# Moving a row-statistics broadcast ahead in TensorE's order, and pairing two PSUM banks for the attention values

## The chip, the cores and the metric

The kernel runs on one core of one Trainium2 chip. The metric is the device time in microseconds of one execution. A core has TensorE (PE in the profile, PEld for its weight loads), VectorE (DVE), ScalarE (ACT), GpSimd (POOL), SyncE (SP) and 16 DMA engines. Each engine runs its own instruction list in order and waits on semaphores that the others increment. TensorE writes its products to PSUM, which has 8 banks of 128 partitions by 512 fp32 columns; ScalarE and VectorE take them out ("drain" them), and a bank can be written anew only after that.

## The reference, cut to what matters

Two transformer layers on x of 512 rows by 1024 columns, all in fp32. The first one:

```
h = rms_norm(x, norm_g);  proj = h @ w_in           # fq, fk, fv, fg, ff, px, pg, sq, sk, sv, sg
fq, fk = rms_norm per head;  fox = softmax(q k^T / 8 + c[t] - c[s], causal) @ fv * silu(fg)     # 8 heads of 64
pool = multiscale_pool(px) * silu(pg);  sb = stick_breaking(sq, sk, sv) * silu(sg)              # 4 heads
x = x + concat(fox, pool, sb) @ w_out
```

The second layer has a latent attention with rotary columns (8 heads, scores over 96 columns, values of 64), a gated short convolution, an output product, a feed-forward block of width 2816 and a gated embedding. Row t of h is x[t] * r[t] * g with r[t] = 1 / sqrt(mean(x[t]^2) + eps).

## The kernel before, in words

Every weight product is made of three fp32r matmuls (`three`, L452 to L456): high part times high part, and two with a low part. A weight chunk of 128x1024 comes by DMA into `raw`; POOL makes `w_hi` (L406) and `w_lo` (L413, two halves of 512) in a ring of four slots, and frees a slot's successor only when PE has used the chunk. `aT_hi` and `aT_lo` hold the transposed left operand in the same two parts.

*The start.* x is loaded in four column groups. PE transposes two column blocks at a time (`turn_columns`, tiles `h1`, banks 4 to 7), ACT writes the high part with the norm gain (`columns_hi`), DVE the low part (`split_lo`). The row factor r isn't in it: it is applied to each product when that is drained. PE multiplies fq (`fq_step`, L555) as the columns arrive; the last two column blocks, 6 and 7, are waited for together by `left_ready(2)` (L583). ACT squares the rows of x ahead of column block 6 (L1106 to L1110) and takes part in the reciprocal root (`rsqrt`: DVE scales, ACT makes Ln and Exp, DVE finishes with three small instructions) behind column block 7 (L1112; DVE L1528 to L1531, which then signals `r_made`). DVE goes on with small instructions for the rotary angles (L1534 to L1547), two memsets of 2x4096 (L1548, L1549), and then `qk_norm(0)` (L1574), which normalises fq per head and lets PE transpose it (tiles `qT`).

PE's order is: fq (banks 0 to 3), fv (banks 4 to 7), qT (4 to 7), fk (0 to 3), R1 (bank 7), sf, pg, kT, lfT, px, fg, y, sg. R1 is a set of four small matmuls that spread r over all partitions (L602 to L607); DVE copies it from bank 7 to `R` (L1576), between `qk_norm(0)` and `qk_norm(T)`. `R` is a factor of the tiles that DVE drains from pg on.

*Banks.* `psum_tiles` (L70) lists every tile with its bank and who drains it, in order; `tile_counts` makes of it the wait `bank_free` of each tile: the drain of the tile listed before it in the same bank. `weights_moving` (L461) takes the waits of its four tiles within the first weight chunk, each ahead of that tile's first matmul: t = 0, 1, 2, 3, with 6 matmuls for a tile and chunk of two column blocks.

*The two softmax attentions* (fox, then the latent one, MLA) use one routine on each engine, one step m for a head and block of 128 rows, 32 steps. In a step PE makes the scores (banks 0 to 2 in turn), transposes the probabilities of step m - 3 (banks 3, 4) and does one piece of a weight product beside it: `sqk_piece` in fox (8 pieces fill a tile: sq0, sq1, sk0, sk1, in banks 5, 7, 5, 7, drained by DVE at steps 8, 16, 24, 32, `sqk_out`), `out2c_piece` in MLA (4 pieces fill a tile, 8 tiles, in banks 5 and 7 in turn, drained by ACT at steps 4, 8, ... 32, `out2c_out`). Each engine does its `beside` part of a step in its own order: DVE's drain comes ahead of its reduction of step m, ACT's ahead of its exponential of step m. After steps 11, 19, 27 and 35 PE makes the values of two heads (`values`, L657) in bank 6, and from the second pair on waits for `pv_drained` of the pair before, which DVE gives in its step 13, 21, 29 (`fox_pair`, `mla_pair`).

Of the kernel before, what the change touches and what calls it, by code (L numbers as in the profile page):

```python
# [7 lines left out]
P = 128  # L8
# [4 lines left out]
ALU = mybir.AluOpType  # L13
# [6 lines left out]
S, D = 512, 1024  # L20
# [20 lines left out]
SLOTS = 4  # L41
RAW = 2
SB_ORDER = (0, 1, 3, 2)
SIDE = (5, 7)

CHUNKS = (("fq", 4), ("fv", 4), ("fk", 4), ("sf", 3), ("pg", 2), ("px", 2), ("fg", 4), ("sg", 2), ("sq", 2),
          ("sk", 2), ("out1", 8), ("lq", 3), ("lkv", 2), ("conv", 12), ("uq", 2), ("uk", 1), ("uv", 1),
# [22 lines left out]
def psum_tiles():  # L70


    tiles = {}
    for k in range(KD):
        tiles["h1", k] = (4 + k % 4, "dve", None)

    def group(name, banks, drainer, width_chunks, n=T):
        for t in range(n):
            chunk = CH[width_chunks[0]] + width_chunks[1] if t == n - 1 else None
            tiles[name, t] = (banks[t % len(banks)], drainer, chunk)  # L80

    group("fq", (0, 1, 2, 3), "act", ("fq", 3))
    group("fv", (4, 5, 6, 7), "act", ("fv", 3))
    for i in range(FOX_H // 2):
        tiles["qT", i] = (4 + i, "act", None)
    group("fk", (0, 1, 2, 3), "act", ("fk", 3))
    tiles["R1", 0] = (7, "dve", None)
    group("sf", (4, 5, 6, 7), "act", ("sf", 2))
    n = 0
    for name in ("pg", "kT", "lfT", "px", "fg", "y", "sg"):  # L90
        for i in range({"kT": FOX_H // 2, "lfT": 1, "fg": 4}.get(name, 2)):
            tiles[name, i] = (n % 8, "act" if name == "kT" else "dve",
                              None if name in ("lfT", "y", "kT") else CH[name] + i)
            n += 1
    for name in ("sq", "sk"):
        for i in range(2):
            tiles[name, i] = (SIDE[i], "dve", CH[name] + i)
    for t in range(T):
        tiles["out1a", t] = (7, "dve", CH["out1"] + 2 if t == T - 1 else None)
    for t in range(T):  # L100
        if t == T - 1:
            for half in range(2):
                tiles["h2", half] = (4 * half, "dve", None)
        tiles["out1b", t] = (4 + t, "dve", CH["out1"] + 6 if t == T - 1 else None)
        tiles["out1c", t] = (t, "dve", CH["out1"] + 7 if t == T - 1 else None)
    for n in range(2, 2 * T):
        tiles["h2", n] = (n // 2 + 4 * (n % 2), "dve", None)
    group("lq", (0, 1, 2, 3), "act", ("lq", 2))
    group("lkv", (4, 5, 6, 7), "act", ("lkv", 1))
    n = 0  # L110
    for j in range(4):
        for i, name in enumerate(("c", "xv", "b")):
            tiles[name, j] = (n % 8, "act" if name == "c" else "dve", CH["conv"] + 3 * j + i)
            n += 1
    for i in range(4):
        tiles["latT", i] = (4 + i, "dve", None)
    tiles["krT", 0] = (0, "act", None)
    for t in range(T):
        for g in range(2):
            tiles["uq", t, g] = (2 * t + g, "act", CH["uq"] + 1 if (t, g) == (T - 1, 1) else None)  # L120
    for i in range(4):
        tiles["uk", i] = (i, "act", CH["uk"] if i == 3 else None)
    tiles["ssc", 0] = (7, "dve", None)
    group("uv", (4, 5, 6, 7), "act", ("uv", 0))
    for i in range(MLA_H):
        tiles["q2T", i] = ((2, 0, 1, 5, 3, 4, 6, 7)[i], "act", None)
    for g in range(2):
        for t in range(T):
            tiles["out2c", g, t] = (SIDE[t % 2], "act", CH["out2c"] + 2 * g + 1 if t == T - 1 else None)
    for t in range(T):  # L130
        for g in range(2):
            tiles["out2a", t, g] = (2 * t + g, "dve" if t < T - 1 else "dve_last",
                                    CH["out2a"] + 2 * g + 1 if t == T - 1 else None)
        if t == 0:
            tiles["ssa", 0] = (7, "dve", None)
    for t in range(T):
        for g in range(2):
            tiles["ple", g, t] = (2 * (t % 2) + g, "act", CH["ple"] + g if t == T - 1 else None)
        if t < 2:
            for n in range(2):  # L140
                tiles["h3", 2 * t + n] = (4 + n, "dve", None)
    for n in range(4, 2 * T):
        tiles["h3", n] = (n, "dve", None)
    for t in range(T):
        for g in range(2):
            tiles["down", t, g] = (2 * t + g, "dve" if t < T - 1 else "dve_last",
                                   CH["down"] + NF - 1 if (t, g) == (T - 1, 1) else None)
        if t == T - 2:
            for n in range(2):
                tiles["xT", n] = (n, "dve", None)  # L150
    for n in range(2, 2 * T):
        tiles["xT", n] = (n, "dve", None)
    for t in range(T - 1):
        tiles["pgate", 0, t] = (t, "act", None)
    tiles["pgate", 0, T - 1] = (T - 1, "act", CH["pgate"] + 3)
    for t in range(T):
        tiles["pgate", 1, t] = (4 + t, "act", CH["pgate"] + 7 if t == T - 1 else None)
    return tiles
# [17 lines left out]
def hybrid_kernel(nc, x_d, w_d, cols_d, pos_d, wpool_d, pt_d, gains_d, out_d):  # L176
    tiles = tile_counts(psum_tiles())
    with ExitStack() as ctx:
# [259 lines left out]
        def _(pe):  # L438
# [132 lines left out]
            for j, ks in pairs:  # L571
                if j == 0:
                    left_ready(1)
                    pe.wait_ge(w_half, 2)
                    for t in range(T):
                        fq_step(t, 0)
                    turn_columns(1)
                    left_ready(1)
                    chunk(CH["fq"])
                    for t in range(T):  # L580
                        fq_step(t, 1)
                else:
                    left_ready(2)  # L583
                    chunk(CH["fq"] + j)
                    for t in range(T):
                        if t == 2 and j < 3:
                            turn_columns(j + 1)
                        for k in ks:
                            fq_step(t, k)
            weights_moving([("fv", t) for t in range(T)], group4("fv"), S)  # L590

            def turn_heads(name, n, width, src, ready, count):
# [6 lines left out]

            turn_heads("qT", FOX_H // 2, P, lambda t, i: qk_raw[:, t, i * P:(i + 1) * P], qk_scaled, 1)  # L600
            weights_moving([("fk", t) for t in range(T)], group4("fk"), S)
            pe.wait_ge(r_made, 1)  # L602
            bank_free(("R1", 0))
            for t in range(T):
                last = mm(tbank(("R1", 0))[:, t * P:(t + 1) * P], stat[:, 3, t:t + 1].broadcast_to([P, P]),
                          ident[:, :], start=True, stop=True)
            last.then_inc(tile_full, 1)  # L607
            weights_moving([("sf", t) for t in range(T)],
                           [(CH["sf"], (0, 1, 2)), (CH["sf"] + 1, (3, 4, 5)), (CH["sf"] + 2, (6, 7))], SF_W)
            for i in range(2):  # L610
# [20 lines left out]
            def softmax_attention(base, heads, width, qT_, kT_, v_, beside, first=None):  # L631
# [25 lines left out]
                def values(i0):  # L657

                    pe.wait_ge(pt_made, base + (i0 + 2) * T)
                    pair = (base // T + i0) // 2  # L660
                    if i0 >= 2:
                        pe.wait_ge(pv_drained, pair)
                    for kb in range(T):
                        for i in (i0, i0 + 1):
                            r0 = (i % 2) * HD
                            last = mm(bank[6][r0:r0 + HD, kb * P:S], v_[:, kb, i * HD:(i + 1) * HD],  # L666
                                      pt_of[i % 3][:, kb, kb * P:S], start=(kb == 0), stop=(kb == T - 1),
                                      skip_group_check=True)
                    last.then_inc(pv_done, 2)
# [365 lines left out]
        def _(act_):  # L1035
# [69 lines left out]
            for k in range(KD):  # L1105
                if k == KD - 2:  # L1106
                    for j in range(KD // 2):
                        act_.wait_ge(x_in[j], 16)
                    for t in range(T):
                        squares(x[:, t, :], t)  # L1110
                columns_hi(k)
            rsqrt(slice(0, T))  # L1112

            def qk_rows(name, base):
                for t in range(T):
# [175 lines left out]

            def pair_out(pair):
                act_.wait_ge(pv_done, FOX_H + 2 * pair + 2)
                out = bank[6][:, :]
                split_hi(aT_hi[:, pair, :], out, col("ga", pair))
                A(sqs[:, 0, :] if pair == 0 else sq2[:, pair % 2, :], out, ACT.Square).then_inc(sq_y, 1)

# [158 lines left out]
        def _(dve):  # L1456
# [66 lines left out]

            dve.wait_ge(g_col_in, 16)
            for k in range(KD):
                split_lo(("h1", k), aT_lo[:, k, :], tbank(("h1", k))[:, :], aT_hi[:, k, :].bitcast(F32),
                         g_col[:, k:k + 1])
            sqn[0] += T  # L1528
            dve.wait_ge(sq_done, sqn[0])
            rsqrt(slice(0, T), D)  # L1530
            V.sem_inc(r_made, 1)  # L1531
            dve.wait_ge(const_in, 48)

            own(V.tensor_copy(pos_f[:, :], pos_i[:, :]))  # L1534
# [12 lines left out]
            own(V.tensor_scalar(col("gq"), col("gq"), HD ** -0.5, None, ALU.mult))  # L1547
            V.memset(q_aug[HD:HD + 2, :, :], 1.0).then_inc(rows_laid, 1)  # L1548
            V.memset(k_aug[HD:HD + 2, :, :], 1.0).then_inc(rows_laid, 1)  # L1549

            def scaled(key, out):
                full(dve, key)
# [19 lines left out]
                    .then_inc(qk_scaled, 1)  # L1572

            qk_norm(0)  # L1574
            full(dve, ("R1", 0))
            drain(("R1", 0), V.tensor_copy(R[:, :], tbank(("R1", 0))[:, :]))  # L1576
            dve.wait_ge(drained["dve"], order[0])
            qk_norm(T)

            dve.wait_ge(drained["act"], tiles["sf", T - 1][3][1])  # L1580
# [72 lines left out]

            def fox_pair(pair):
                dve.wait_ge(pv_done, 2 * pair + 2)
                V.tensor_tensor(gate[:, pair, :], bank[6][:, :], gate[:, pair, :], ALU.mult)\
                    .then_inc(pv_drained, 1)

            def sqk_out(m):
# [144 lines left out]
            group_rms("ssc", slice(60, 64))  # L1804

            def mla_pair(pair):
                out = bank[6][:, :]
                dve.wait_ge(sq_y, 4 + pair + 1)
                split_lo(None, aT_lo[:, pair, :], out, aT_hi[:, pair, :].bitcast(F32), col("ga", pair))
                if pair > 0:  # L1810
# [230 lines left out]
```

## Time and profile before

| | before |
|---|---|
| median of 3 runs | 985.37 us (985.11 to 985.47) |
| profiled execution | 985.11 us |
| its span, first to last instruction | 983.4 us |
| mean granted clock of TensorE | 0.981 |
| PE busy | 934.0 us |
| POOL, DVE, ACT busy | 467.9, 375.4, 335.3 us |

The span is 1.7 us shorter than the execution's own time. Busy time of PE is modelled: an interval in which PE streams and an interval between two of its matmuls can look alike. A granted clock of 1.00 is 2.4 GHz, 0.50 is 1.2 GHz. In a row of the timeline the bracket gives the idle time of the engine ahead of the instruction and what ended it.

### The profile page before, as it was taken

The numbers are of one execution on the slowest core, as the hardware profiler recorded it, in microseconds if no ns is written. First come the engines' busy times: TensorE is split into PE (matmuls) and PEld (weight loads), VectorE is DVE, ScalarE is ACT, GpSimd is POOL, SyncE is SP. The second block draws the span as 40 slices with busy tenths as digits, with TensorE's granted clock in tenths as the row PEclk, the third lists the DMA queues.
The fourth block names the chain that finished last, engine by engine and source line by source line (L and its number), as shares of the span: only waits on it lengthen the run. The fifth ranks groups of instructions, "written<-read, shape, count | busy, mean of one in ns | idle before, by whom it ended". The sixth has DMA issues, their size and how long they took to land.

```text
span 983.4 us, 12488 instructions
## 1 busy us (share of the span) xinstructions
PE 934.0 (95%) x4484; PEld 750.6 (76%) x4484; DVE 375.4 (38%) x635; ACT 335.3 (34%) x659; POOL 467.9 (48%) x368
## 2 busy tenths in 40 slices
PE   7999999999997999989998799999999999999996
PEld 5879877655676988767766688888888888887784
DVE  1734454557226174554647840000000021223723
ACT  2343314445303210256644552222222223233521
POOL 7867764130066576641233655444444445554422
PEclk9999999997998999999999999999999999999999
DMA  6332321110021232311111143323232323232121
GB/s 221 108 129 87 107 101 51 44 43 1 1 85 66 78 116 86 106 65 44 43 65 43 66 129 107 107 85 107 85 107 86 106 86 107 85 107 86 63 90 61
DMA packets 26121, 82.58 MB, mean 84 GB/s; under 512 B 3920, under 2 KB 6096, under 8 KB 26080
## 3 DMA queue, kind: packets, MB, share of 16 engines
q1 hardware_dynamic: 23712, 78.65, 23.1%
q10 hardware_dynamic: 2368, 3.36, 1.1%
q8 instruction: 28, 0.46, 0.2%
q14 instruction: 13, 0.11, 0.0%
HBM read 79.87 MB, written 2.10 MB: 83 GB/s over the span
## 4 chain that ended last, share of the span: by engine, by line
PE 46%; issue 25%; POOL 19%; DVE 6%; ACT 2%; DMA 1%; POOLq 0%; ACTq 0%; SPq 0%; DVEq 0%
POOL w_lo L413 19%; PE bank L454 11%; PE bank L456 11%; PE bank L455 11%; PE bank L643 3%; PE bank L511 3%; PE bank L722 2%; PE bank L666 2%; PE bank L712 1%; DMA raw<-in_weights 1%; PE bank L735 1%; DVE h L1472 1%; DVE aT_lo L1496 0%; ACT aT_hi L1052 0%; PE bank L645 0%
## 5 line engine op out<-in xcount | busy, mean ns | idle before, releaser
L413 POOL TENSOR_TENSOR w_lo<-raw,w_hi 128x512 fp32r<-128x512 f32 x282 | 387.5, 1397 | 246.4 <-ACT w_hi L1052 240.9
L454 PE MATMUL bank<-w_hi,aT_hi 128*128 128x512 f32 (+4 forms) x600 | 232.5, 387 | 22.1 <-POOL w_lo L413 6.1
L454 PE MATMUL bank<-aT_hi,w_hi 128*128 128x512 f32 (+1 forms) x600 | 230.4, 384 | 1.9 <-DVE arena L1888 1.2
L456 PE MATMUL bank<-aT_hi,w_lo 128*128 128x512 f32 (+1 forms) x600 | 226.9, 378 | 0.0
L455 PE MATMUL bank<-aT_lo,w_hi 128*128 128x512 f32 (+1 forms) x600 | 226.9, 378 | 0.0
L455 PE MATMUL bank<-w_lo,aT_hi 128*128 128x512 f32 (+4 forms) x600 | 226.4, 377 | 0.0
L456 PE MATMUL bank<-w_hi,aT_lo 128*128 128x512 f32 (+4 forms) x600 | 226.1, 377 | 0.0
L406 POOL TENSOR_SCALAR w_hi<-raw 128x1024 fp32r<-128x1024 f32 x65 | 73.3, 1127 | 244.1 <-PE bank L456 221.2
L1052 ACT ACTIVATE w_hi<-raw 128x1024 fp32r<-128x1024 f32 x76 | 80.5, 1061 | 247.7 <-PE bank L456 220.0
L454 PEld LDWEIGHTS bank<-w_hi,aT_hi 128*128 128x128 f32 x600 | 115.1, 192 | 44.5 <-POOL w_lo L413 7.6
L456 PEld LDWEIGHTS bank<-w_hi,aT_lo 128*128 128x128 f32 x600 | 115.0, 192 | 20.1
L454 PEld LDWEIGHTS bank<-aT_hi,w_hi 128*128 128x128 f32 x600 | 113.0, 188 | 22.6 <-DVE arena L1888 1.4
L456 PEld LDWEIGHTS bank<-aT_hi,w_lo 128*128 128x128 f32 x600 | 112.9, 188 | 21.2
L455 PEld LDWEIGHTS bank<-w_lo,aT_hi 128*128 128x128 f32 x600 | 115.4, 192 | 17.3
L455 PEld LDWEIGHTS bank<-aT_lo,w_hi 128*128 128x128 f32 x600 | 113.0, 188 | 19.6 <-issue 0.2
L1888 DVE TENSOR_TENSOR arena<-arena,bank 128x512 f32 (+1 forms) x22 | 15.1, 688 | 199.3 <-PE bank L456 193.2
L1895 DVE TENSOR_TENSOR aT_lo<-arena,aT_hi 128x512 fp32r<-128x512 f32 x22 | 26.1, 1194 | 81.6 <-ACT aT_hi L1052 81.6
L1194 ACT ACTIVATE h<-bank,negmax 128x128 f32<-128x128 f32 (+1 forms) x64 | 33.9, 530 | 49.4 <-DVE negmax L1640 49.0
L511 PE MATMUL bank<-ident,h 128*128 128x128 f32 x224 | 38.6, 286 | 12.7 <-DVE h L1472 6.2
L1640 DVE TENSOR_REDUCE negmax<-bank 128x1 f32<-128x128 f32 (+1 forms) x64 | 31.3, 490 | 50.6 <-PE bank L645 49.3
L643 PE MATMUL bank<-arena 66*128 66x128 f32 (+7 forms) x128 | 45.7, 438 | 0.8 <-DVE arena L1553 0.8
L511 PEld LDWEIGHTS bank<-ident,h 128*128 128x128 f32 x224 | 25.8, 147 | 26.0 <-DVE h L1472 11.9
(174 smaller groups left out, 781.2 us busy)
## 6 DMA issues: line engine op xcount, KB each, us to landing
raw<-in_weights SPq DMA_DIRECT2D x142, 512.0 KB, 3.2
x<-in_x SPq DMA_DIRECT2D x4, 512.0 KB, 7.8
y_out<-x SPq DMA_DIRECT2D x8, 256.0 KB, 2.0
g_post<-in_gains ACTq DMA_DIRECT2D x3, 512.0 KB, 4.1
g_pre<-in_gains ACTq DMA_DIRECT2D x2, 512.0 KB, 4.6
arena<-in_pt ACTq DMA_DIRECT2D x1, 512.0 KB, 4.6
wpool<-in_wpool ACTq DMA_DIRECT2D x1, 128.0 KB, 5.7
cols<-in_cols ACTq DMA_DIRECT2D x1, 43.0 KB, 5.6
```

The costliest lines, as they stand in the source:

```text
L406: nc.gpsimd.tensor_scalar(w_hi[:, s, :], raw[:, r, :], 1.0, 1.0, ALU.mult, ALU.mult).then_inc(hi_made, 1)
L413: lo = nc.gpsimd.tensor_tensor(w_lo[:, s, at], raw[:, r, at], w_hi[:, s, at].bitcast(F32), ALU.subtract)
L454: mm(out, st_hi, mv_hi, start=start, stop=False)
L455: mm(out, st_hi, mv_lo, start=False, stop=False)
L456: return mm(out, st_lo, mv_hi, start=False, stop=stop)
L511: return nc.tensor.transpose(out, in_, ident[:, :])
L643: mm(out[:, 0:kw], qT_[0:width, i, qb * P:(qb + 1) * P], kT_[0:width, i, 0:kw], start=True, stop=False)
L666: last = mm(bank[6][r0:r0 + HD, kb * P:S], v_[:, kb, i * HD:(i + 1) * HD], pt_of[i % 3][:, kb, kb * P:S], start=(kb == 0), stop=(kb == T - 1),
L1052: return A(out, in_, ACT.Copy, scale=scale)
L1194: A(P_buf[:, n % 4, 0:kw], bank[n % 3][:, 0:kw], ACT.Exp, bias=negmax[:, n % 8:n % 8 + 1], accum_out=esum[:, n % 8:n % 8 + 1]).then_inc(ex ...
L1640: V.tensor_reduce(negmax[:, n % 8:n % 8 + 1], bank[n % 3][:, 0:kw], AX_X, ALU.max, negate=True)\
L1895: V.tensor_tensor(aT_lo[:, slot, :].unsqueeze(1), act[:, bass.ds(k, 1), :], aT_hi[:, slot, :].bitcast(F32).unsqueeze(1), ALU.subtract).the ...
```

## The change

Two things, in one diff:

1. ACT and DVE do the reciprocal root of the rows ahead of column block 6 instead of behind block 7. PE makes R1 between fq and fv instead of between fk and sf, still in bank 7; so the tile ahead of fv's fourth one in bank 7 is R1. DVE copies R after the two memsets and ahead of `qk_norm(0)`.
2. The values of odd head pairs go to bank 7, those of even pairs stay in bank 6, and `values` waits for the drain of the pair two before. The tiles beside the attentions (sq, sk, out2c) all use bank 5.

```diff
-SIDE = (5, 7)
+SPARE = 5
@@ psum_tiles
     group("fq", (0, 1, 2, 3), "act", ("fq", 3))
+    tiles["R1", 0] = (7, "dve", None)
     group("fv", (4, 5, 6, 7), "act", ("fv", 3))
...
     group("fk", (0, 1, 2, 3), "act", ("fk", 3))
-    tiles["R1", 0] = (7, "dve", None)
...
-            tiles[name, i] = (SIDE[i], "dve", CH[name] + i)
+            tiles[name, i] = (SPARE, "dve", CH[name] + i)
...
-        tiles["q2T", i] = ((2, 0, 1, 5, 3, 4, 6, 7)[i], "act", None)
+        tiles["q2T", i] = ((2, 0, 1, SPARE, 3, 4, 6, 7)[i], "act", None)
...
-            tiles["out2c", g, t] = (SIDE[t % 2], "act", CH["out2c"] + 2 * g + 1 if t == T - 1 else None)
+            tiles["out2c", g, t] = (SPARE, "act", CH["out2c"] + 2 * g + 1 if t == T - 1 else None)
@@ TensorE
+            pe.wait_ge(r_made, 1)
+            bank_free(("R1", 0))
+            for t in range(T):
+                last = mm(tbank(("R1", 0))[:, t * P:(t + 1) * P], stat[:, 3, t:t + 1].broadcast_to([P, P]),
+                          ident[:, :], start=True, stop=True)
+            last.then_inc(tile_full, 1)
             weights_moving([("fv", t) for t in range(T)], group4("fv"), S)
...
             weights_moving([("fk", t) for t in range(T)], group4("fk"), S)
-            (the same seven lines)
...
-                    if i0 >= 2:
-                        pe.wait_ge(pv_drained, pair)
+                    if i0 >= 4:
+                        pe.wait_ge(pv_drained, pair - 1)
...
-                            last = mm(bank[6][r0:r0 + HD, kb * P:S], v_[:, kb, i * HD:(i + 1) * HD],
+                            last = mm(bank[6 + pair % 2][r0:r0 + HD, kb * P:S], v_[:, kb, i * HD:(i + 1) * HD],
@@ ScalarE
                     for t in range(T):
                         squares(x[:, t, :], t)
+                    rsqrt(slice(0, T))
                 columns_hi(k)
-            rsqrt(slice(0, T))
@@ VectorE
             for k in range(KD):
+                if k == KD - 2:
+                    sqn[0] += T
+                    dve.wait_ge(sq_done, sqn[0])
+                    rsqrt(slice(0, T), D)
+                    V.sem_inc(r_made, 1)
                 split_lo(("h1", k), aT_lo[:, k, :], tbank(("h1", k))[:, :], aT_hi[:, k, :].bitcast(F32),
                          g_col[:, k:k + 1])
-            (the same four lines)
...
             V.memset(k_aug[HD:HD + 2, :, :], 1.0).then_inc(rows_laid, 1)
 
+            full(dve, ("R1", 0))
+            drain(("R1", 0), V.tensor_copy(R[:, :], tbank(("R1", 0))[:, :]))
+            dve.wait_ge(drained["dve"], order[0])
...
             qk_norm(0)
-            (the same three lines)
             qk_norm(T)
```

`fox_pair`, `mla_pair` and ACT's `pair_out` read `bank[6 + pair % 2]` accordingly.

## Rows read from the trace of the kernel before

**Rows 1.** The page, part 1: busy us (share of the span) and instructions.
```profile
PE 934.0 (95%) x4484; PEld 750.6 (76%) x4484; DVE 375.4 (38%) x635; ACT 335.3 (34%) x659; POOL 467.9 (48%) x368
```
**Rows 2.** Timeline of PE, first layer's start: start us, us, instruction.
```profile
30.88 0.39 PE L454 MATMUL bank<-w_hi,aT_hi 128*128 128x512 f32 x1
...
36.32 0.39 PE L454 MATMUL bank<-w_hi,aT_hi 128*128 128x512 f32 x1
...
40.40 0.39 PE L454 MATMUL bank<-w_hi,aT_hi 128*128 128x512 f32 x1
...
59.35 0.87 PE L511 MATMUL bank<-ident,arena 128*128 128x128 f32 x6 [1.10 <-DVE arena L1571]
```
**Rows 3.** The waits of PE, 154 to 216 us: total us, times, longest.
```profile
PE bank L511 <- ACT PT L1052: 0.8, 1, 0.8
PE bank L643 <- DVE arena L1553: 0.8, 1, 0.8
PE bank L666 <- ACT PT L1052: 0.7, 1, 0.7
```
**Rows 4.** Timeline of ACT: the end of the last of four squares of x.
```profile
27.25 0.19 ACT L1066 ACTIVATION_READ_ACCUMULATOR PT<-x 128x1 f32 x1
```
**Rows 5.** Timeline of DVE, 20 to 125 us.
```profile
28.64 1.65 DVE L1472 SCALAR_TENSOR_TENSOR aT_lo<-bank,g_col,aT_hi 128x512 fp32r<-128x512 f32 x2 [4.69 <-ACT aT_hi L1052]
30.43 0.74 DVE L1477 TENSOR_SCALAR stat<-stat 128x4 f32<-128x4 f32 x1
31.68 0.72 DVE L1487 TENSOR_TENSOR stat<-stat 128x4 f32<-128x4 f32 x1 [0.51 <-ACT stat L1059]
...
33.68 1.25 DVE L1534 CAST pos_f<-pos_i 128x4 f32<-128x4 int32 x1
...
41.02 0.20 DVE L1543 TENSOR_SCALAR cs<-cs 128x64 f32<-128x64 f32 x1
...
42.68 3.47 DVE L1548 MEMSET arena<- 2x4096 f32 x1 [0.91 <-DVE cols L1547]
46.95 3.47 DVE L1549 MEMSET arena<- 2x4096 f32 x1 [0.80 <-issue]
...
84.05 0.69 DVE L1576 COPY R<-bank 128x512 f32<-128x512 f32 x1 [24.75 <-PE bank L605]
```
**Rows 6.** Timeline of POOL: two chunks of the ring.
```profile
33.61 2.55 POOL L413 TENSOR_TENSOR w_lo<-raw,w_hi 128x512 fp32r<-128x512 f32 x2
36.67 1.05 POOL L406 TENSOR_SCALAR w_hi<-raw 128x1024 fp32r<-128x1024 f32 x1 [0.51 <-PE bank L456]
```
**Rows 7.** The chain of work that ended last: start us, us, R1.
```profile
83.12 0.89 PE bank L605 x8
```
**Rows 8.** Windows: length, PE, PEld, DVE, ACT, POOL busy (x), PEclk, DMA share, GB/s.
```profile
433.00:446.00 13.00, 8.23 (x37) 6.74 (x36) 5.35 (x18) 4.71 (x11) 3.91 (x4) 0.74 0.12 41
543.00:552.00 9.00, 4.56 (x19) 3.69 (x18) 7.00 (x6) 3.86 (x8) 5.33 (x3) 0.81 0.33 117
```
**Rows 9.** Timeline, fox step 8: first matmul of sq1, DVE's drain of sq0.
```profile
167.13 0.48 PE L454 MATMUL bank<-aT_hi,w_hi 128*128 128x512 f32 x1
...
167.22 0.68 DVE L1472 SCALAR_TENSOR_TENSOR arena<-bank,R 128x512 f32<-128x512 f32 x1
```
**Rows 10.** Timeline, MLA steps 4 and 12: a piece's first matmul, ACT's drain.
```profile
453.03 0.48 PE L454 MATMUL bank<-w_hi,aT_hi 128*128 128x512 f32 x1
...
453.56 0.69 ACT L1052 ACTIVATE arena<-bank,stat 128x512 f32<-128x512 f32 x1
...
466.20 0.69 ACT L1052 ACTIVATE arena<-bank,stat 128x512 f32<-128x512 f32 x1
...
468.17 0.48 PE L454 MATMUL bank<-w_hi,aT_hi 128*128 128x512 f32 x1
```
**Rows 11.** DVE's drains of fox values (line L1656); the second pair's values (chain).
```profile
L1656 DVE TENSOR_TENSOR arena<-bank,arena x4: 683/683/692, 178.2 to 217.7; 128x512 f32<-128x512 f32 x4
...
188.33 2.30 PE bank L666 x16
```

More of the change, by code:

```diff
@@ L601, in _ @@
             weights_moving([("fk", t) for t in range(T)], group4("fk"), S)
[L602 to L607, printed above, removed]
             weights_moving([("sf", t) for t in range(T)],
@@ L1293, in pair_out @@
                 act_.wait_ge(pv_done, FOX_H + 2 * pair + 2)
-                out = bank[6][:, :]
+                out = bank[6 + pair % 2][:, :]
                 split_hi(aT_hi[:, pair, :], out, col("ga", pair))
@@ L1525, in _ @@
             for k in range(KD):
+                if k == KD - 2:
[3 more added lines that the diff above has]
+                    V.sem_inc(r_made, 1)
                 split_lo(("h1", k), aT_lo[:, k, :], tbank(("h1", k))[:, :], aT_hi[:, k, :].bitcast(F32),
                          g_col[:, k:k + 1])
[L1528 to L1531, printed above, removed]
             dve.wait_ge(const_in, 48)
@@ L1574, in _ @@
             qk_norm(0)
-            full(dve, ("R1", 0))
-            drain(("R1", 0), V.tensor_copy(R[:, :], tbank(("R1", 0))[:, :]))
-            dve.wait_ge(drained["dve"], order[0])
             qk_norm(T)
@@ L1655, in fox_pair @@
                 dve.wait_ge(pv_done, 2 * pair + 2)
-                V.tensor_tensor(gate[:, pair, :], bank[6][:, :], gate[:, pair, :], ALU.mult)\
+                V.tensor_tensor(gate[:, pair, :], bank[6 + pair % 2][:, :], gate[:, pair, :], ALU.mult)\
                     .then_inc(pv_drained, 1)
@@ L1806, in mla_pair @@
             def mla_pair(pair):
-                out = bank[6][:, :]
+                out = bank[6 + pair % 2][:, :]
                 dve.wait_ge(sq_y, 4 + pair + 1)
```

## The prediction

> **What bounds the kernel now.** The page comes first: TensorE is busy for 95% of the span, no other engine for half of it [rows 1]. So a change pays only where PE waits, and costs where it makes PE wait. Then the two places that the diff touches, in the timelines. At the start PE goes through fq, fv, qT and fk with a single gap, 1.10 us ahead of the transposes qT, which wait for DVE's normalised q [rows 2]. In fox's attention PE has three short waits in 62 us, two for ACT's probabilities and one at the start for a gate; no wait names a drain of a side tile or of the values [rows 3]. The reader should see that PE sets the pace in both places, so a new wait of PE adds its length to the time, unless an old one behind it shrinks.
>
> **Part 1, the statistics and R1.** What can be won is small: the 1.10 us. R1 itself is 0.89 us of PE [rows 7] and only moves.
>
> *The two last column blocks.* The squares of x end at 27.44 (27.25 + 0.19) [rows 4]. From DVE's first instruction of the root (30.43) to the first one behind it (33.68) are 3.25 us, Ln and Exp of ACT among them [rows 5]. The low parts of blocks 6 and 7, 1.65 us together from 28.64, now come behind the root. Starting at 27.5 the root ends at 30.75; its first instruction would fall on the start of one of POOL's, which costs some 0.5 more, so I take 31.2, and 32.85 for the low parts. PE asks for them at 30.88 [rows 2]: a new wait of 2.0 us. Were no DVE instruction held up, the root takes about 2 us and the wait is 0.7.
>
> *Bank 7.* This is the largest term. PE does the rest of fq (30.88 to 36.32 before, 5.44 us), then R1 (0.89), then the first chunk of fv for three tiles, 18 matmuls (36.32 to 40.40, 4.08 us) [rows 2, 7]. From 32.9 that ends at 43.3. The fourth tile lies in bank 7 and now waits for DVE's copy of R. DVE gets there only behind 14 small instructions and two memsets. Before, the small ones took from 33.68 to 41.78 (the first memset's 42.68 less the 0.91 idle), 8.1 us; one of 64 columns took 0.20 beside an idle POOL, while the cast of 4 columns took 1.25 beside POOL's splits [rows 5, 6]. They now start at 32.95. POOL is in a split until 36.16 and starts the next one only when PE has ended fq [rows 6], now at 38.3. So some four of them pass by 36.2 and the ten others, at 0.20 to 0.25, by 38.6. The memsets with the idle time ahead of each end at 50.42, 8.64 us behind 41.78; I keep that length, as both have it with POOL busy at different moments: 47.3. The copy is 0.69 [rows 5], with its hand-over 0.9: PE goes on at 48.2, after a wait of 4.9 us. Before, that matmul stood at 40.40 [rows 2]. Shift: 7.8 us; the wait of 2.0 and R1's 0.89 lie inside it.
>
> The Trainium skill's page "SBUF — State Buffer", section "SBUF: two separate sides", has VectorE and GpSimd shut each other out for a whole instruction where VectorE reads two SBUF inputs or runs in a two-port mode. The rows on the cast and on the 64 columns agree. By that rule the sum is as above; were the 8.1 us a fixed length, it would be 1.8 us more.
>
> *The clock.* An idle stretch of 4.9 us doesn't come free. Around the idle 4.8 us before 439.6 the mean granted clock is 0.74 over 13 us, so 6.8 us at 1.2 GHz; around the one before 548, 0.81 over 9 us, so 3.4 us [rows 8]. At half rate, and with some of the low time inside the gap itself, that costs 1.4 to 2.7 us. I take 2.0.
>
> *What goes.* PE now ends fv at 48.2 + 78 matmuls at 0.227 (17.7) + 2.0 = 67.9. q is ready some 8.9 us behind the copy of R, near 57. The 1.10 us are gone; nothing is late next, since the banks of fk have been drained by then. R1's 0.89 us goes from the place behind fk. DVE's waiting for R ahead of `qk_norm(T)` ends too, but PE has no wait for that. **Part 1: 7.8 + 2.0 - 1.1 - 0.9 = +7.8 us.** Bounds: with every small DVE instruction at 0.2, DVE has R at 43.5 and PE asks at 42, so the shift is 3.1, no clock is lost, and the part is +1.1. With all as slow as before the copy ends near 50.4: a shift of 10.0, 3.4 of clock, +11.4. The rows are nearer to the middle, as POOL is known to stand idle for part of the time.
>
> **Part 2, the banks.** What it removes is a wait that PE doesn't have: DVE drains a pair's values from 178.2 on, PE starts the next pair's at 188.33, 9.4 us after the drain's end [rows 11]. Gain 0. It costs the second side bank. A side tile's first matmul now waits until the tile before it is out of bank 5.
> - *Fox.* At step 8 PE starts the tile sq1 at 167.13, and DVE drains sq0 from 167.22 to 167.90 [rows 9]: with 0.05 for the hand-over a wait of 0.82 us. Steps 16 and 24 repeat it to 0.01 us. DVE can't be earlier, as its drain stands behind its work of step 7. 3 x 0.82 = 2.5 us.
> - *MLA.* At step 4 PE starts the next tile at 453.03, ACT drains from 453.56 to 454.25 [rows 10]: 1.27 us with the hand-over. Steps 8, 16 and 24 are alike. At steps 12, 20 and 28 the values stand ahead of the tile, and ACT has ended at 466.89 what PE wants at 468.17: no wait. 4 x 1.27 = 5.1 us.
>
> Behind each such wait stand PE's next scores, so DVE and ACT are late by the same amount; PE's few waits for them aren't next to these places and give nothing back. **Part 2: +7.6 us**, bounds 0 (PE's modelled busy time hides slack that takes it all) and 12 (all seven in MLA).
>
> **Sum.** 7.8 + 7.6 = 15.4 on the profiled execution's 985.11 (span 983.4): 1000.5. It stands 0.26 under the median; on that, 1000.7. I say 1000.6. Behind the attentions nothing depends on when they end: PE paces the weights. But five later stretches of low clock after gaps of PE may grow or vanish as all moves by 8 to 15 us, each worth up to 1.7 us either way; I give that 3 us.
>
> **The rivals.**
> - *The clock falls in the attentions.* PE then pauses for 0.8 to 1.3 us every few steps, among matmuls that fill only 66 or 96 rows of the array. For it: low stretches have followed gaps of PE. Against: in fox the pauses are short, and the gaps ahead of the low stretches shown were 4 to 5 us long. Price 1.7 us for a stretch of 3.4 us at half rate [rows 8]; two to four of them, 1004 to 1007. The Trainium skill's "TensorE: Matmul & The Clock Gate", section "A second HAM failure mode: psum-queue depth-cycling", tells of a kernel whose short idle times between groups of matmuls, as it cycled through PSUM banks, made the clock go up and down. That is this rival; no row of before shows it for pauses of 1.3 us. Chance 0.15.
> - *The side tiles' drains are hidden.* If the attention's pace were DVE's and ACT's chain, PE's late piece would eat slack: 985.1 + 7.8 = 993. For it: PE's busy time is modelled. Against: PE has three short waits in the whole stage [rows 3], and DVE is busy 35.5 of its 59 us. Chance 0.08.
> - *DVE is early enough with R.* Part 1 is then +1 to +2: 994. It needs the memsets shorter than before or the root free of POOL. Chance 0.06.
> - *The other side: PE did wait for the drain of the values.* If the six `values` calls that waited held PE, the second bank would return up to 3 us each, 18 us, and win against 15.4: 982. It decides from the point where DVE's drain of one pair ends later than PE's last transposes before the next. The 9.4 us of slack speak against it. Chance 0.03.
>
> The forecast has the remaining 0.68, its own range 997 to 1004.
>
> **How the numbers follow.** The range of 8 in 10 is 994 to 1006: down to the cases near 993 to 994, of which it takes in part, and up into the falling clock. A difference of 0.2% (2 us) is about what can be told from no change. Faster by more: 0.03. Within: 0.01, where both parts fall to their lower bounds. Slower: 0.96.
>
> **What would show it.** A gap of PE near 30.9 of about 2 us released by the low part of block 7; one near 43 of about 5 us, released by DVE's copy of R, which would stand near 47.5, directly behind the second memset; granted clock 0.5 right behind it; no gap ahead of qT. In fox three gaps of 0.8 released by DVE's scaled drain, in MLA four of 1.27 released by ACT's. Values in bank 7 without any change of their distance. I am wrong if the gap near 43 is under 3 or over 7.5 us, if MLA has seven gaps or none, or if the time is under 994.

## The result and the profile after

| | before | after |
|---|---|---|
| median of four runs | 985.42 us (985.11 to 986.70) | 1001.59 us (998.28 to 1004.55) |
| ratio | | 1.0167, 95% interval 1.014 to 1.0194 |
| profiled execution, its span | 985.11, 983.4 us | 1002.73, 1001.0 us |
| mean granted clock | 0.981 | 0.977 |

The change makes the kernel 16 us slower. All thirteen executions of the kernel after that are on record took 998.28 to 1006.78 us, their median is 1001.99. The profiled execution lies 1.1 us above the median, and 17.6 us above that of before; the account below is made on these two executions.

The page, part 1, of the kernel after. Busy times stand as before [rows 1] within 5 us, so most of the time went into waits:

```profile
PE 938.9 (94%) x4484; PEld 751.4 (75%) x4484; DVE 377.0 (38%) x635; ACT 334.7 (33%) x659; POOL 465.5 (47%) x368
```

The waits of PE over the whole span, after: who was waited for, then the total in us, how many, the longest.

```profile
PE bank L454 <- DVE R L1553: 7.1, 1, 7.1
...
PE bank L454 <- ACT arena L1052: 5.1, 5, 1.1
...
PE bank L454 <- DVE arena L1472: 2.0, 3, 0.7
...
PE bank L454 <- DVE aT_lo L1472: 1.7, 1, 1.7
```

The change brought all of these but one wait of 0.7 us in the second line, which was there before. The first is bank 7 and the copy of R; the second holds ACT's drains of MLA's side tiles, four waits of 1.1; the third DVE's drains of fox's side tiles; the last the low parts of column blocks 6 and 7. In the timeline of PE, after, each stands in its place (start us, us, instruction, idle time ahead of it and what ended it):

```profile
31.89 0.50 PE L454 MATMUL bank<-w_hi,aT_hi 128*128 128x512 f32 x1 [1.75 <-DVE aT_lo L1472]
...
49.77 0.80 PE L454 MATMUL bank<-w_hi,aT_hi 128*128 128x512 f32 x1 [7.14 <-DVE R L1553]
...
69.60 1.91 PE L511 MATMUL bank<-ident,arena 128*128 128x128 f32 x16
...
177.37 0.47 PE L454 MATMUL bank<-aT_hi,w_hi 128*128 128x512 f32 x1 [0.68 <-DVE arena L1472]
...
466.29 0.47 PE L454 MATMUL bank<-w_hi,aT_hi 128*128 128x512 f32 x1 [1.10 <-ACT arena L1052]
```

Against [rows 2], PE reaches fv's fourth tile at 49.77 instead of 40.40, 9.37 us later, and qT at 69.60 instead of 59.35, 10.25 later. The gap of 1.10 ahead of qT is gone: 9.37 - 1.10 leaves 8.27, so some 2.0 us were lost between bank 7 and qT. The windows of the kernel after show where (length, busy time of PE, PEld, DVE, ACT and POOL, granted clock, DMA share, GB/s):

```profile
49.00:54.00 5.00, 4.23 (x10) 3.36 (x11) 4.03 (x6) 1.95 (x3) 1.04 (x1) 0.50 0.06 7
164.00:225.00 61.00, 58.37 (x313) 39.82 (x313) 36.13 (x102) 30.58 (x95) 15.34 (x13) 1.00 0.12 39
464.00:522.00 58.00, 53.35 (x289) 36.00 (x289) 32.73 (x92) 33.05 (x98) 10.84 (x9) 1.00 0.06 19
521.00:531.00 10.00, 8.20 (x37) 4.32 (x36) 3.17 (x7) 4.81 (x12) 5.03 (x5) 0.83 0.39 129
```

The clock stood at its lower level, 1.2 GHz, for the five microseconds from 49 on. It stood at 2.4 GHz through fox and through MLA up to 522, with all seven waits for side tiles in it. MLA's stage ends at 529, and in its last microseconds the clock fell: the last window has 0.83. There the values of the last pair took 4.01 us, where they took 2.37 before:

```profile
507.90 2.37 PE L666 MATMUL bank<-PT,arena 128*64 128x512 f32 x16 [0.69 <-ACT PT L1052]
```

What DVE did before it came to R, after (the answer to [rows 5]):

```profile
31.98 0.44 DVE L1535 CAST pos_f<-pos_i 128x4 f32<-128x4 int32 x1
32.45 3.97 DVE L1537 TENSOR_SCALAR cs<-cols,pos_f 128x16 f32<-128x16 f32 x4
...
36.92 0.74 DVE L1472 SCALAR_TENSOR_TENSOR cs<-cs 128x64 f32<-128x64 f32 x3
...
37.92 1.00 DVE L1472 SCALAR_TENSOR_TENSOR cs<-cs 128x64 f32<-128x64 f32 x1
38.96 1.31 DVE L1546 TENSOR_SCALAR cs<-cs 128x64 f32<-128x64 f32 x1
...
41.24 3.47 DVE L1549 MEMSET arena<- 2x4096 f32 x1 [0.91 <-DVE cols L1548]
45.52 3.47 DVE L1550 MEMSET arena<- 2x4096 f32 x1 [0.80 <-issue]
49.02 0.69 DVE L1553 COPY R<-bank 128x512 f32<-128x512 f32 x1
```

and POOL in the same time, after (the answer to [rows 6]):

```profile
33.58 2.54 POOL L413 TENSOR_TENSOR w_lo<-raw,w_hi 128x512 fp32r<-128x512 f32 x2
37.81 1.04 POOL L406 TENSOR_SCALAR w_hi<-raw 128x1024 fp32r<-128x1024 f32 x1 [1.68 <-PE bank L456]
38.94 2.53 POOL L413 TENSOR_TENSOR w_lo<-raw,w_hi 128x512 fp32r<-128x512 f32 x2
```

The two views are to be laid side by side. Until 36.12 POOL splits: five of DVE's small instructions take 4.4 us. From then to 37.81 POOL stands idle, and the six instructions from 36.46 to 37.89 take 1.4 us. At 37.81 POOL starts the next chunk, and the next two instructions of DVE take 1.00 and 1.31 us, where equal ones took 0.22 and 0.20 before, beside an idle POOL (the second is in [rows 5]). The fourteenth, of one column, takes 0.14. PE asked for bank 7 at 49.77 - 7.14 = 42.63, and the copy of R came directly behind the second memset, at 49.02.

In the attentions the distance between the values of two pairs tells the price. The chain of work that ended last, within the attentions, after (start us, us):

```profile
183.42 2.30 PE bank L666 x16
199.46 2.30 PE bank L666 x16
...
480.00 2.30 PE bank L666 x16
496.48 2.30 PE bank L666 x16
...
525.17 4.01 PE bank L666 x16
```

The same chain before:

```profile
173.19 2.30 PE bank L666 x16
...
465.41 2.30 PE bank L666 x16
480.55 2.31 PE bank L666 x16
```

In fox it is 16.04 us; before it was 188.33 [rows 11] less 173.19, 15.14: 0.90 for a wait whose idle time the timeline gives as 0.68. In MLA it is 16.48 against 15.14: 1.34 for an idle time of 1.10. So the idle time in the view is a little under what the wait costs. Three of the one and four of the other are 2.7 + 5.4 = 8.1 us.

The account of the 17.6 us: 9.3 at the start (10.25 less the R1 of 0.9 that went from behind fk; fox begins 9.3 us later), 8.1 for the waits in the attentions, and 0.2 that is left of stretches of low clock that came, went and grew: MLA's last values (+1.6), one near 566 that lasts 6.8 us instead of 3.4 (+1.5), and at the end the one at 929, which is gone, with some of POOL's waiting (some -2.7).

### The profile page after: what moved, and what is told of

Its sections match the earlier page's. It is cut to its first block, busy times and chain, and to the rows that moved or that the text cites. A ratio compares the mean times of both kernels' runs of the same rounds, so it can differ in the third digit from the quotient of the medians.

```text
span 1001.0 us, 12486 instructions
## 1 busy us (share of the span) xinstructions
PE 938.9 (94%) x4484; PEld 751.4 (75%) x4484; DVE 377.0 (38%) x635; ACT 334.7 (33%) x659; POOL 465.5 (47%) x368
## 4 chain that ended last, share of the span: by engine, by line
PE 46%; issue 25%; POOL 19%; DVE 6%; ACT 3%; DMA 1%; POOLq 0%; SPq 0%; DVEq 0%; ACTq 0%
POOL w_lo L413 19%; PE bank L454 11%; PE bank L456 11%; PE bank L455 11%; PE bank L643 3%; PE bank L511 3%; PE bank L666 2%; PE bank L722 2%; PE bank L712 1%; PE bank L735 1%; DMA raw<-in_weights 1%; ACT PT L1066 1%; DVE h L1472 1%; ACT aT_hi L1052 0%; DVE aT_lo L1496 0%
```

## The experiments

The theory after the result: the whole loss is two things that don't touch each other. (a) Bank 7 is asked for by fv's fourth tile long before DVE comes to R, and DVE comes late because of two memsets and of instructions that POOL holds up. (b) One side bank instead of two makes PE wait for each tile's drain. The rivals: that the second bank for the values returned something; that short pauses bring the clock down in the attentions; that the clock, not the wait, is the price of (a).

**Each part by itself.** Only part 1 of the diff, and only part 2:

> Only part 1 (root ahead of block 6, R1 ahead of fv, copy of R behind the memsets), banks as before. Theory 'bank 7': the wait of fv's fourth tile of about 7 us with its low clock stands here as in the full change: 9.3 us more than before, near 994.7. Rival 'the parts act on one another' (the later stretches of low clock in the full change come from part 2 alone or from the shift alone): 992 to 998, to be read from the granted clock behind 500 us.

> Only part 2 (values in banks 6 and 7, all side tiles in bank 5). Theory 'side bank': three waits in fox that lengthen the distance of the values by 0.9 us each and four in MLA of 1.34 us each, 8.1 us more than before, near 993.5. Rival 'clock': short pauses make the clock fall, with low stretches inside the MLA stage: 995 to 1000. Rival 'slack': no difference, 985.4.

Part 1 alone: 994.70 us (993.08 to 996.38) against 984.52, ratio 1.0105 (1.0078 to 1.0132). Part 2 alone: 992.05 us (989.89 to 993.89), ratio 1.0089 (1.0062 to 1.0115). The two differences, 10.2 and 7.5 us, add up to 17.7; together they were 16.2, which these few runs can't tell apart. Part 1 has its two waits by itself (timeline of PE, part 1 alone), and its values stand 15.14 us apart, as before:

```profile
31.82 0.50 PE L454 MATMUL bank<-w_hi,aT_hi 128*128 128x512 f32 x1 [1.46 <-DVE aT_lo L1472]
49.73 0.79 PE L454 MATMUL bank<-w_hi,aT_hi 128*128 128x512 f32 x1 [7.14 <-DVE R L1552]
```

**The second values bank taken out.** All side tiles in bank 5, the values in bank 6 with the wait of before:

```diff
-            tiles[name, i] = (SIDE[i], "dve", CH[name] + i)
+            tiles[name, i] = (SPARE, "dve", CH[name] + i)
...
-            tiles["out2c", g, t] = (SIDE[t % 2], "act", ...
+            tiles["out2c", g, t] = (SPARE, "act", ...
```

> Side tiles all in bank 5, but the values stay in bank 6 with their waits as before. Theory: the second values bank is worth nothing, so this equals part 2 alone, within 0.5 us, near 993.5. Rival 'values wait': the doubled bank has given something back, and without it the time is 2 us or more above part 2 alone.

995.24 us (990.49 to 997.81), ratio 1.0107 (1.0067 to 1.0147), which overlaps that of part 2. The chain's rows, side tiles alone:

```profile
175.99 2.30 PE bank L666 x16
192.03 2.30 PE bank L666 x16
...
472.53 2.30 PE bank L666 x16
489.01 2.31 PE bank L666 x16
```

16.04 and 16.48 us, the distances of part 2 to 0.01 us. The bank pair for the values gives nothing back in the attentions; the loss there is that of the side bank. The median alone would have said otherwise: it stands 3.2 us above part 2's, and 2 us or more was what the rival asked for. The profiled executions, 5.5 us apart, show where: 2.0 are there when fox's second values begin (175.99 against 174.03), as the gap ahead of qT is 2.52 us instead of 1.32 and a stretch of low clock stands behind it (0.89 from 55 to 70), and 2.9 more lie between fox and MLA's second values (472.53 against 467.66), none of them in a wait for values.

**A side tile's first piece one step later.** Part 2, with PE doing the first two pieces of each side tile in its second step, so that the drain has a step more:

```diff
-                    if m < steps:
+                    if m < steps and (m == 0 or m % per):
+                        if m > 1 and m % per == 1:
+                            beside(m - 1)
                         beside(m)
```

> Part 2 with one edit: the first piece of each side tile but the first is made one step later, ahead of that step's own piece. The drain keeps its place. Theory 'side bank': what costs is that the tile's first matmul comes before the drain's end, by 0.8 us in fox and 1.3 us in MLA; one step later (1.2 us or more) nearly all of it is gone: 985.5 to 987. Rival 'clock or PSUM itself' (the cost is in using one bank and not in that wait): stays near 993.5.

986.38 us (985.02 to 991.83, nine runs), ratio 1.0035 (1.0005 to 1.0064). The waits of PE for a side tile's drain are gone. The chain's rows, first piece later:

```profile
172.97 2.30 PE bank L666 x16
188.32 2.30 PE bank L666 x16
...
465.02 2.30 PE bank L666 x16
480.65 2.30 PE bank L666 x16
```

15.35 and 15.63 us apart, where part 2 had 16.05 and 16.48. So the drain's wait was the cause, and most of it goes with the order alone. 0.2 to 0.5 us a pair stays, and its cause is open.

One more piece of part 2's price is open: the low clock over MLA's last values. They take 3.98 to 4.07 us in all five profiled kernels with one side bank, this one among them, where no side tile is waited for any more; in the eight with two side banks they take 2.37 or 2.38 in seven and 4.07 in one (the rotation by row blocks, below). The gaps of PE just ahead of them, 0.2 to 0.7 us for ACT and DVE, are there in every one. So those 1.6 us go with the side bank more often than not, but not by its waits, and no run shows by what.

**R copied ahead of the memsets.** Part 1, with the three lines of the copy moved ahead of the two memsets:

> Part 1 with one edit: DVE copies R from bank 7 ahead of the two memsets instead of behind them. Theory 'bank 7': the copy then stands near 41, PE asks for the bank at 42.6, so the wait of 7.1 us and the low clock behind it are gone; the root's 1.5 us and R1's 0.9 stay, the 1.1 ahead of qT may go: qT near 60.5, time as before, 984 to 986. Rival 'moving the root or R1 itself costs': near part 1 alone, 993 or more.

985.69 us (979.71 to 988.03, ten runs) against 985.03, ratio 1.0006 (0.9979 to 1.0033). The wait for bank 7 is gone: PE stands at the qT transposes at 60.00 us without a gap, and the timeline of DVE, R first, has the copy behind the last small instruction:

```profile
38.80 1.31 DVE L1546 TENSOR_SCALAR cs<-cs 128x64 f32<-128x64 f32 x1
40.04 0.14 DVE L1548 TENSOR_SCALAR cols<-cols 128x1 f32<-128x1 f32 x1
40.22 0.69 DVE L1550 COPY R<-bank 128x512 f32<-128x512 f32 x1
```

The memsets' 8.7 us, with their idle times, stood in front of a copy that PE awaited. Without that wait part 1 neither wins nor loses: PE is at qT 0.65 us later than before [rows 2], as R1 and a wait of 0.83 for the low parts lie ahead of it, and saves R1's 0.9 behind fk.

**The wait filled with matmuls.** Part 1, with 30 more matmuls of PE behind R1 (five tiles of fv's first chunk made once more), to part the price of the clock from that of the wait:

```diff
             last.then_inc(tile_full, 1)
+            hi, lo = chunk(CH["fv"])
+            for t in (0, 1, 2, 0, 1):
+                bank_free(("fv", t))
+                for kk in range(2):
+                    at, st = slice(kk * S, (kk + 1) * S), left(kk, t)
+                    three(tbank(("fv", t))[:, :], st[0], st[1], hi[:, at], lo[:, at], ...)
```

> Part 1 with 30 more matmuls on PE between R1 and fv: the first chunk's products of tiles 0, 1, 2, 0, 1, made and then made again by fv itself. They take 6.8 of the 7.1 us in which PE waited for bank 7. Theory 'clock': the clock now stays up, so from the fourth tile's first matmul (near 49.7 as in part 1) to qT are 17.9 us instead of 20.1: qT near 67.7, 2 us less than part 1 alone, near 992.5. Rival 'the clock was not the cause': qT at 69.8 or later.

992.06 us (989.13 to 993.47, five runs), ratio 1.0081 (1.0053 to 1.011); part 1 alone had 1.0105. PE goes on with bank 7 at 49.85, as late as in part 1, but after a gap of 0.34 us, and the same window as above, with the wait filled, reads:

```profile
49.00:54.00 5.00, 4.66 (x21) 3.54 (x20) 4.03 (x7) 1.96 (x3) 2.20 (x2) 1.00 0.08 19
```

21 matmuls instead of 10 (part 1 alone has 10 in this window too), at 2.4 GHz. From bank 7 to qT PE took 67.67 - 49.85 = 17.8 us instead of 69.84 - 49.73 = 20.1. So the low clock behind the gap costs 2.3 us in these two executions, and the wait itself the rest of part 1. The medians point the same way, but their intervals overlap.

**POOL held back.** Part 1, with POOL waiting for the last of DVE's angle instructions (the thirteenth small one) ahead of its next chunk, to see what the small ones take by themselves:

```diff
                     if a == SLOTS:
                         masks()
+                        pool.wait_ge(angles, 1)
```

> Part 1 with one more wait on POOL: after the masks it starts fv's first chunk only when DVE's rotary angles are done. Theory 'shared port': DVE's small instructions are slow because POOL runs beside them; without POOL the root and the 14 small ones take some 5 us less, memsets end near 43, PE waits for bank 7 at most 1.6 us and the clock stays up: 6 to 7.5 us less than part 1 alone, 986 to 989. Rival 'their length is their own': R's copy stays near 49, and fv's first chunk comes later on top: 994 to 996.

984.26 us (979.80 to 986.49, ten runs), ratio 0.999 (0.9968 to 1.0011), a little under the 986 to 989 expected. The timeline of DVE, POOL held back:

```profile
29.91 0.17 DVE L1536 CAST pos_f<-pos_i 128x4 f32<-128x4 int32 x1
30.11 1.04 DVE L1538 TENSOR_SCALAR cs<-cols,pos_f 128x16 f32<-128x16 f32 x4
...
34.08 3.47 DVE L1550 MEMSET arena<- 2x4096 f32 x1 [0.91 <-DVE cols L1549]
...
41.86 0.69 DVE L1553 COPY R<-bank 128x512 f32<-128x512 f32 x1
```

The cast takes 0.17 us instead of 1.25 [rows 5], the four of 16 columns 1.04 instead of 3.97, all fourteen 3.3 us (29.91 to 33.17, the memset's start less its 0.91) instead of 8.3. The memsets keep their length. So it was POOL that held them up, each by up to one POOL instruction (1.05 to 1.3 us). The Trainium skill's page "SBUF — State Buffer", section "SBUF: two separate sides", calls the port pair that VectorE shares with GpSimd an exclusive lock for a whole instruction, where VectorE reads two SBUF inputs or runs in a two-port mode; these rows agree with such a lock. PE still has gaps of 0.66 us for POOL's late chunk and of 0.95 for R, and part 1 in this form costs nothing that ten runs can tell.

**Both parts mended.** The whole change with R copied ahead of the memsets and the side tiles' first piece later:

> The whole change with two edits: R is copied ahead of the memsets, and each side tile but the first starts one step later. Theory: the two waits (bank 7; side tile ahead of its bank's drain) are all that the change costs, so it comes back to the time before plus what the late tiles cost by themselves (0.2 us in eight steps of fox, 0.5 in MLA, 2.5 in all): 985 to 988. Rival 'something else in the whole change costs' (two values banks and one side bank together, or the early root): 991 or more.

987.71 us (984.97 to 991.11, ten runs) against 985.51, ratio 1.0019 (0.9998 to 1.004). Values 15.36 and 15.65 us apart. Of the 16 us, 2.2 are left, which ten runs can't tell from none, and the change still wins nothing. The second values bank takes away a wait that PE didn't have. The early R1 takes away the 1.10 us ahead of qT, but the early root puts a wait for the low parts in their place (2.05 us in this profiled execution).

**Where a gain was.** The trace of before has two waits of PE that come from an order written by hand. One is the 1.10 us ahead of qT [rows 2], behind two memsets that DVE does first. The other lies in the clock window in [rows 8]:

```profile
439.63 0.79 PE L454 MATMUL bank<-w_hi,aT_hi 128*128 128x512 f32 x1 [4.77 <-DVEq L1801]
```

In it uv's rest waits in bank 7 for a tile of a statistic (ssc) which DVE reaches only behind the rotation of MLA's queries. The next kernel is the one before with the memsets behind `qk_norm(0)`, and with ssc in bank 3 and behind uv (ACT's root behind its drains of uv):

```diff
-            V.memset(q_aug ...); V.memset(k_aug ...)     # ahead of qk_norm(0)
+            V.memset(q_aug ...); V.memset(k_aug ...)     # behind it
...
-    tiles["ssc", 0] = (7, "dve", None)
     group("uv", (4, 5, 6, 7), "act", ("uv", 0))
+    tiles["ssc", 0] = (3, "dve", None)
```

> A version against before, not the change: the two memsets go behind qk_norm(0), which should take the 1.10 us ahead of qT; and the sums of squares ssc of the second layer, which lie in bank 7 ahead of uv's fourth tile and are drained by DVE only behind the rotation of q (PE waits 4.77 us there, low clock behind it), are made after uv in bank 3, with ACT's root behind its drains of uv. Theory 'a tile that a busy engine drains, in the bank that the next group needs': both waits go, -1.1, -4.8 and up to -2.7 of clock: 976 to 980. Rival 'the next wait takes its place' (q2T's transposes wait for the same rotation, which ends at 438.2): only 1 to 2 us are won.

980.14 us (975.26 to 983.09, twelve runs) against 985.03, ratio 0.9954 (0.9933 to 0.9976). It is faster, and qT has no gap ahead of it, but a new wait took the second one's place. Timeline of PE, both waits moved:

```profile
435.20 5.59 PE L511 MATMUL bank<-ident,arena 128*96 128x128 f32 x32 [4.96 <-DVEq L1794]
```

The transposes of the rotated queries now wait for the rotation itself (L1794). Two theories: DVE starts the rotation late, as it waits for all of uq's drains, or POOL holds it up. The first was tried by letting DVE rotate row block t as soon as its own two tiles are drained:

```diff
-            dve.wait_ge(drained["act"], tiles["uq", T - 1, 1][3][1])
             for t in range(T):
+                dve.wait_ge(drained["act"], tiles["uq", t, 1][3][1])
```

> The version with the late memsets and ssc in bank 3, and one more edit: DVE rotates q of row block t as soon as ACT has drained that block's two tiles, instead of all eight. PE's wait of 5.0 us ahead of q2T is for this rotation, and DVE stood idle 5.7 us ahead of it. Theory: the rotation ends 3 to 5 us earlier, PE's wait shrinks to 0 to 2 us and the low clock behind it goes: 3 to 6 us less than that version, 974 to 977. Rival: the rotation is bound by its own 24 instructions beside POOL, so only 1 to 2 us.

980.50 us (977.70 to 983.11), ratio 0.9955 (0.9939 to 0.9972): no gain over the one above, where 3 to 6 us had been expected. DVE starts 2 us earlier and ends where it ended, at 435.1. Timeline of DVE, rotation by row blocks:

```profile
420.96 1.36 DVE L1754 TENSOR_TENSOR arena<-PT 128x128 f32<-128x128 f32 x1
422.35 1.27 DVE L1755 TENSOR_TENSOR arena<-PT 128x128 f32<-128x128 f32 x1
423.66 0.29 DVE L1750 TENSOR_TENSOR PT<-arena,cs 128x128 f32<-128x128 f32 x1
```

Eleven of its 24 instructions take 1.08 to 1.36 us, each beside one of POOL's, the others 0.29. So in the last kernel POOL starts the chunks of out2c, which PE needs only later, behind the rotation:

```diff
-            splits(0, SHARED, False)
+            splits(0, CH["out2c"] - 2, False)
+            for c in range(CH["out2c"] - 2, CH["out2c"] + 2):
+                if c == CH["out2c"]:
+                    pool.wait_ge(roped, 2)
+                split(c, c % SLOTS, False)
+            splits(CH["out2c"] + 2, SHARED, False)
```

> The version with the wait by row block, and one more: POOL starts the chunks of out2c, the first of which PE uses 10 us later, only when DVE has ended the rotation of q. Of the rotation's 24 instructions 11 took 1.1 to 1.4 us beside POOL, the others 0.29. Theory 'shared port': all take about 0.3 us, the rotation ends at 425 instead of 435, PE's 4.0 us ahead of q2T and the low clock behind them go: 5 to 7 us less, 973 to 976. Rival: POOL is late with out2c for PE, or the instructions stay slow: 979 or more.

972.75 us (971.00 to 977.00, six runs) against 982.42, ratio 0.989 (0.9852 to 0.9929): 1.1% under the kernel before, and the fastest of all. The interval lies wholly under those of the two versions before it. All 24 instructions take 0.29 us, the last from 426.38, and PE waits for the rotation no more; the 0.61 us that are left ahead of q2T are for DVE's root of ssc (L1806), which comes behind it now. Timeline of PE and window, POOL held behind the rotation:

```profile
435.56 1.95 PE L516 MATMUL bank<-ident,arena 128*96 128x128 f32 x16 [0.61 <-DVEq L1806]
```
```profile
433.00:446.00 13.00, 12.39 (x78) 9.92 (x78) 7.16 (x20) 8.95 (x27) 8.31 (x8) 1.00 0.53 175
```

Against [rows 8] PE is busy for 12.39 of the 13 us instead of 8.23, at a clock of 1.00 instead of 0.74. (The counts, 78 and 37, aren't of the same matmuls.)

## Why the prediction came out as it did

The time was 1001.6, the prediction 1000.6, in its range, and the paths that it named are the ones that the traces show. By its steps:

- *The two last column blocks.* A wait of 2.0 us forecast, 1.75 measured (1.46 with part 1 alone), for the reason given. The root began at 26.56 instead of 27.5, since x came in 0.9 us earlier in this execution, and took 3.5 us where 3.7 was forecast; PE asked 0.7 us earlier too.
- *Bank 7.* The shift of 7.8 us is the term of the sum that was too small: 9.4 measured, an idle time of 7.1 where 4.9 was forecast. The ends of its sum hold: PE asked at 42.6 (forecast 43.3), memsets with their idle time took 8.7 (8.64), and the copy stood directly behind the second. What missed is the fourteen small instructions: 8.3 us instead of 5.7, from a start 1.0 us earlier. The rule used, that those beside POOL are slow, held; the timetable of POOL did not. Five and not four passed by the end of its split, and it began the next chunk at 37.81 instead of 38.3, since PE ended fq earlier, and caught the last two of 64 columns, 2.3 us instead of 0.4. The fixed length of 8.1 us that the prediction named and didn't take comes nearer to the result, but not as a rule: with POOL held back the same fourteen took 3.3. (By the prediction's own figures it would have added 8.1 less 5.7, so 2.4 us and not 1.8.)
- *The clock.* 2.0 us forecast behind that gap; 2.0 by the shift of qT, 2.3 by the run with the wait filled. The forecast was a choice between 1.4 and 2.7.
- *What goes.* The gap ahead of qT went (1.1), and R1 from behind fk (0.9). Part 1 is so +9.3 in the trace and +10.2 by its own run, where +7.8 was forecast.
- *Part 2.* Three waits in fox, four in MLA, none at steps 12, 20 and 28, each released by the named drain: 2.7 + 5.4 where 2.5 + 5.1 was forecast; 7.5 by its own run against 7.6. The bank pair gained nothing, by the distances in the run without it.
- *The later low clock.* Stretches from MLA's last values on came and went, 1.5 to 2.7 us each, and left 0.2 us. That they cancelled is luck: the prediction gave 3 us of range for them.

The misses are of one sign, 1.5 us at the start and 0.5 in the attentions; that the time came within 1.0 of the forecast comes also from the median lying 1.1 us under the profiled execution, relative to which the account is +2.2.

Of the rivals, the falling clock in the attentions asked for two to four stretches. The windows show none around the seven pauses of 0.7 to 1.1 us, and one, of 1.6 us in price, over MLA's last values, behind gaps that were there before the change; so the rival fails in the main, and what brought that one stretch is open. The Trainium skill's "TensorE: Matmul & The Clock Gate", section "A second HAM failure mode: psum-queue depth-cycling", tells of a kernel whose short idle times between groups of matmuls made the clock go up and down; behind these seven it stayed at 1.00. That the drains are hidden fell with part 2's run, that DVE is early enough with R with the 7.1 us, and that PE had waited for the values' drain with the run that left the values in one bank. One sentence was wrong in its own right: 2 us isn't about what can be told from no change. Single executions of the kernel before came out between 978.8 and 991.1 us over 76 of them, and ratios from nine or ten runs still had intervals 0.4 to 0.6% wide.

## What to carry to other kernels

A tile put into a bank ties the group that next uses that bank to everything that its drainer does first; before moving one, read off the drainer's timeline what stands ahead of the drain, and set small things that nobody awaits (memsets here) behind it. A second bank pays where PE waits for the drain, not where the drain is long done: here one bank was taken where it hid 0.9 to 1.3 us seven times and given where 9.4 us of slack lay. And short VectorE instructions on a path that TensorE awaits should be kept apart from GpSimd's work: holding GpSimd back until VectorE had ended (16.0 us of idle time instead of 6.6) took a wait of 4.0 us down to 0.6.

## What the runs showed of the hardware

The time of one kernel varies with the mean granted clock of the execution: over 76 executions of the kernel before it ran from 0.977 to 0.987, and the correlation with the time is -0.96. Written as time at the lower level (twice the missing share times the span, 25 to 46 us), each microsecond of it goes with 0.52 us of time. So two kernels are best compared over many runs, or by the places where their traces differ.

Short VectorE instructions took 0.17 to 0.29 us alone, and up to 1.0 to 1.4 us when they began beside a GpSimd instruction (half a split takes 1.3), from a cast of 4 columns to a tensor_tensor of 128. A run of short ones beside a steadily working GpSimd thus goes at about GpSimd's pace (the four of 16 columns took 3.97 us beside it and 1.04 without), while the memsets and the copy out of PSUM kept their length (3.47 and 0.69 us) in every run.
